# Splitting GpSimd's 2048-column subtraction of a weight unit into four of 512 columns

## The diff under test

GpSimd's subtraction of one unit is issued as consecutive pieces of 512 columns: four for a whole unit, two for the units that it shares with VectorE. Only the last piece raises the semaphore; the wait in front, the data and the result are the same.

```diff
             def lower(u, loop=None):
                 pool.wait_ge(sem["w_hi_done"], val(split_at, u, loop) + 1)
                 n = UNIT if loop else units[u].n // 2 if u in shared_lo else units[u].n
-                nc.gpsimd.tensor_tensor(w_lo[:, split_at[u] % 2, 0:n], raw[:, u % 2, 0:n],
-                                        w_hi[:, split_at[u] % 2, 0:n].bitcast(F32),
-                                        ALU.subtract).then_inc(sem["w_lo_done"], 1)
+                for part in range(0, n, 512):
+                    cols = slice(part, min(part + 512, n))
+                    ins = nc.gpsimd.tensor_tensor(w_lo[:, split_at[u] % 2, cols], raw[:, u % 2, cols],
+                                                  w_hi[:, split_at[u] % 2, cols].bitcast(F32), ALU.subtract)
+                ins.then_inc(sem["w_lo_done"], 1)
```

## What the kernel has to compute

```python
def reference(x, c, ctx, c_ctx, ada_w, ..., w_in, ..., w_up, w_down, mem_2, ..., w_in_2, ..., w_gate_up_2, w_down_2, norm_final_2):
    x = first_block(x, c, ctx, c_ctx, ...)     # Fourier mix + latent attention, then squared-ReLU MLP
    return second_block(x, mem_2, ...)         # gated delta net + band attention, memory attention, gated MLP

def sq_relu_mlp(h, w_up, w_down):              # in first_block
    return jnp.square(jax.nn.relu(h @ w_up)) @ w_down

# in second_block
    qa, ka, va, za, alpha, beta, qb, kb, vb, ga, gb = _split_cols(h @ w_in[l], IN_SPLITS)
    ...
    x = x + y @ w_o[l]
    x = x + _memory_xattn(rmsnorm_2(x, norm_xattn[l]), rmsnorm_2(mem, norm_mem[l]), w_mq[l], w_mkv[l], w_mo[l])
    gate, up = _split_cols(rmsnorm_2(x, norm_ffn[l]) @ w_gate_up[l], (D_FF_2, D_FF_2))
    x = x + (jax.nn.silu(gate) * up) @ w_down[l]
```

## Where the time went without the edit

| | before |
|---|---|
| time, median of 3 runs | 2428.72 us (2428.69 to 2430.9) |
| the profiled execution's own time | 2432.62 us, span 2430.8 us |
| TensorE matmul (PE) busy | 2295.5 us, 94% |
| VectorE (DVE) busy | 1006.0 us, 41% |
| ScalarE (ACT) busy | 826.0 us, 34% |
| GpSimd (POOL) busy | 768.6 us, 32%, in 210 instructions |
| DMA | 201.73 MB, mean 83 GB/s |
| the chain that ended last | PE 79%, DVE 7%, ACT 2%, POOL 2% of the span |

### Its profile

The page is one execution under the profiler, slowest core; times in us unless marked ns, Lnnn a source line. Parts: engine busy times, 40 slices in busy tenths (PEclk is TensorE's granted clock), DMA queues, the critical chain, the costliest instruction groups (busy, mean ns, idle before and its releaser), DMA issues.

```text
span 2430.8 us, 28920 instructions
## 1 busy us (share of the span) xinstructions
PE 2295.5 (94%) x11748; PEld 1870.4 (77%) x11748; DVE 1006.0 (41%) x1591; ACT 826.0 (34%) x1200; POOL 768.6 (32%) x210
## 2 busy tenths in 40 slices
PE   6999999979999979999999999999899899999998
PEld 3767778768888868979888888575688788788886
DVE  2445845552211247475665301615364345322102
ACT  3354443232322334242433423423323343222212
POOL 0322933333434423021120343030243323443432
PEclk9988999989999989999999999999899999999999
DMA  6412323513232222011110223121133222323231
GB/s 236 135 43 68 122 73 103 165 52 104 87 104 93 97 76 87 14 57 35 36 48 23 64 93 100 40 78 40 56 105 100 93 85 70 101 89 104 87 104 53
DMA packets 179907, 201.73 MB, mean 83 GB/s; under 512 B 3557, under 2 KB 170961, under 8 KB 179665
## 3 DMA queue, kind: packets, MB, share of 16 engines
q1 hardware_dynamic: 176848, 190.97, 24.3%
q10 hardware_dynamic: 2944, 9.15, 1.0%
HBM read 195.92 MB, written 4.19 MB: 82 GB/s over the span
## 4 chain that ended last, share of the span: by engine, by line
PE 79%; DVE 7%; issue 2%; ACT 2%; POOL 2%; DMA 1%; ACTq 0%; SPq 0%; DVEq 0%; POOLq 0%
PE ps L1914 19%; PE ps L1916 18%; PE ps L1915 18%; PE ps L2240 4%; PE ps L2014 3%; PE ps L2437 2%; PE ps L2428 2%; PE ps L2206 2%; POOL w_lo L650 2%; PE ps L2435 1%; PE ps L2202 1%; PE ps L2008 1%; PE ps L1961 1%; PE ps L1963 1%; PE ps L1962 1%
## 5 line engine op out<-in xcount | busy, mean ns | idle before, releaser
L650 POOL TENSOR_TENSOR w_lo<-raw,w_hi 128x2048 fp32r<-128x2048 f32 (+1 forms) x150 | 682.3, 4549 | 1458.6 <-ACT w_hi L723 1458.5
L1914 PE MATMUL ps<-h_hi,w_hi 128*128 128x512 f32 x1384 | 565.5, 409 | 23.0 <-POOL w_lo L650 8.5
L1916 PE MATMUL ps<-h_hi,w_lo 128*128 128x512 f32 x1384 | 547.1, 395 | 0.0
L1915 PE MATMUL ps<-h_lo,w_hi 128*128 128x512 f32 x1384 | 546.5, 395 | 0.0
L723 ACT ACTIVATE w_hi<-raw 128x2048 fp32r<-128x2048 f32 x150 | 285.7, 1904 | 407.6 <-PE ps L1916 397.9
L1914 PEld LDWEIGHTS ps<-h_hi,w_hi 128*128 128x128 f32 x1384 | 264.8, 191 | 99.4 <-issue 35.8
L1916 PEld LDWEIGHTS ps<-h_hi,w_lo 128*128 128x128 f32 x1384 | 264.4, 191 | 58.5
L1915 PEld LDWEIGHTS ps<-h_lo,w_hi 128*128 128x128 f32 x1384 | 265.1, 192 | 53.3 <-issue 1.8
L1447 DVE SCALAR_TENSOR_TENSOR score_b<-ps,bias_b 128x128 f32<-128x128 f32 (+1 forms) x64 | 31.4, 490 | 170.4 <-POOL bias_b L705 106.1
L1914 PE MATMUL ps<-g_hi,w_hi 128*128 128x512 f32 x256 | 101.0, 394 | 0.0
L1916 PE MATMUL ps<-g_hi,w_lo 128*128 128x512 f32 x256 | 100.4, 392 | 0.0
(11 more groups left out here) (383 smaller groups left out, 4053.3 us busy)
## 6 DMA issues: line engine op xcount, KB each, us to landing
raw<-w_in SPq DMA_DIRECT2D x48, 1024.0 KB, 5.2
raw<-w_down SPq DMA_DIRECT2D x27, 1024.0 KB, 5.0
raw<-ada_w SPq DMA_DIRECT2D x24, 1024.0 KB, 5.1
raw<-w_gate_up SPq DMA_DIRECT2D x22, 1024.0 KB, 5.1
raw<-w_up SPq DMA_DIRECT2D x16, 1024.0 KB, 5.4
raw<-w_mkv SPq DMA_DIRECT2D x8, 1024.0 KB, 5.4
raw<-w_out SPq DMA_DIRECT2D x4, 1024.0 KB, 5.4
raw<-w_a_out SPq DMA_DIRECT2D x4, 1024.0 KB, 5.2
```

The costliest lines, as they stand in the source:

```text
L650: nc.gpsimd.tensor_tensor(w_lo[:, split_at[u] % 2, 0:n], raw[:, u % 2, 0:n], w_hi[:, split_at[u] % 2, 0:n].bitcast(F32), ALU.subtract).the ...
L1914: T.matmul(out_, wh, hi, start=start, stop=False, skip_group_check=True)
L1915: T.matmul(out_, wh, lo, start=False, stop=False, skip_group_check=True)
L1916: return T.matmul(out_, wl, hi, start=False, stop=stop, skip_group_check=True)
```

## Measured

Run time stayed within half a per cent, down by 0.37%.

The kernel takes 2421.76 us (median of 7 runs, 2414.27 to 2423.83) against 2429.3 us before (median of 7 runs, 2426.8 to 2432.55). The ratio is 0.9963, 95% interval 0.9954 to 0.9972: faster by some 9.0 us (0.0037 x 2429.3); the medians lie 7.5 us apart. The prediction was 2420.5 us. The execution profiled after the change took 2423.8 us, one of the slower of the seven.

What follows compares the result with a forecast made beforehand. The prediction took TensorE, busy for 94% of the span, to bound the kernel; gains of some 19 us less 8 us of loss, put at about 10 and shaded to 8, gave 2420.5 us, range 2408 to 2433 us.

Steps and rivals of the forecast that it cites:

- a VectorE operation waits for one GpSimd instruction: VectorE operations beside a running lower half: 4.56 us for 512 columns; with 512-column pieces, a wait of at most about 1.4 us.
- A unit of 48 matmuls: Weight unit on TensorE: its 48 full matmuls were to keep TensorE for some 19 us.
- a longer lower half is mostly hidden: GpSimd's lower halves beside TensorE's weight units: finishing a microsecond later was to be mostly hidden.
- The sums of squares: Two sums of squares on VectorE, stretched beside GpSimd's lower halves: to give back about 3 us each.
- The memory softmax: Stretched VectorE operation in the memory softmax: to give back 3 us.
- Two softmax scalings of the first attention: Two stretched VectorE scalings in the first attention: to give back 2 us each.
- Convolutions and scalings of the delta output: Three convolutions and three scalings in the delta net: 1 us each, 6 us together, as each may meet the next piece.
- strongest rival: VectorE runs beside GpSimd pieces: engines alternate, only a loss of about 9 us remains, 2438 us; chance of slower 0.18.
- The cost on GpSimd: Nine lower-half pieces on the chain of waits: up to 1.0 us each, a loss of 6 to 9 us.
- 19 less 8: Whole kernel: some 19 us of gains less 8 us of loss, stated as about 10 us net, shaded to 8.

## Looking back

### Why the prediction was right in its sum, and where its terms missed

The main cause of the gain: at five places in the kernel a VectorE instruction sat out a whole 4.5 us subtraction of GpSimd's while TensorE stood waiting behind it (at four of them for that instruction itself, at the start of the kernel for a weight unit that came late because of it). With pieces of 512 columns the instruction sits out one piece. With only the five units split that run beside these places, the kernel took 2414.65 us against 2428.79 us before; with the other 145 split and these five whole it took 2440.93 us. With no unit split, and two of the five subtractions merely started after the sum beside them, it took 2420.08 us, and TensorE's two waits there fell from 8.0 to 4.1 us.

The Trainium skill, SBUF — State Buffer, section "Who interferes with whom", says that VectorE and GpSimd share a pair of ports which one instruction holds from its start to its end, while the other is fully blocked, and that a VectorE instruction with two inputs in SBUF contends with a GpSimd instruction that reads SBUF. By that rule the one that begins second gets on only after the first has ended, and the trace agrees: a sum of two tiles that began 0.47 us after a 4.50 us subtraction took 4.58 us, to 0.55 us after the subtraction's end, and beside pieces 1.35 us.

- **That a VectorE operation waits for one GpSimd instruction, and that splitting shortens this: right.** The sum of squares, 4.58 us before, became 1.35 us.
- **A unit of 48 matmuls was to keep TensorE for some 19 us: wrong, though nothing in the sum hangs on it.** That adds 48 durations of 0.39 us, which overlap. The matmuls start 0.23 us apart, and a unit takes some 11 us. That a longer lower half is mostly hidden held all the same: at most units the matmuls came no later.
- **The sums of squares were to give 3 us each: a little too much.** They gave 2.35 and 2.36 us. The sum behind the first one met the next piece and took 1.57 us, where it had taken 0.79 us.
- **The memory softmax was to give 3 us: right.** One matmul step there shortened by 3.23 us.
- **Two softmax scalings of the first attention were to give 2 us each: wrong.** They sit out other GpSimd instructions, the multiplications by the modulation's weights, which the change leaves whole. That a scaling is long was read from the chain without looking which instruction of GpSimd ran beside it. After the change:

```profile
291.31 3.61 POOL L670 TENSOR_TENSOR raw<-raw,silu_c 128x2048 f32<-128x2048 f32 x1
...
292.01 3.32 DVE L1460 TENSOR_SCALAR prob<-prob,at_stat 128x768 f32<-128x768 f32 x1
```

- **Convolutions and scalings of the delta output were to give 1 us each: wrong, this is where time was lost.** It is the mechanism that the prediction named as its strongest rival: VectorE has one instruction after another ready there, and the engines alternate piece by piece. Before, in the second of three pairs of the delta net, one scaling of 3.62 us was followed by convolutions of 0.48 and 0.75 us (4.85 us together); after, the three take 1.62, 1.50 and 1.67 us (4.79 us). TensorE's wait of 3.85 us became two of 1.49 and 2.20 us. Before:

```profile
1160.41 3.62 DVE L1782 TENSOR_TENSOR o_tok<-o_tok,o_stat 128x1024 f32<-128x1024 f32 x1
...
1164.09 1.34 PE L2014 MATMUL ps<-const,o_tok 128*128 128x128 f32 x8 [3.85 <-DVE o_tok L1782]
```

Behind the split wait the granted clock stayed at 1.2 GHz for 6.8, 10.2 and 10.2 us in the three pairs, where it had been 3.4 us in each, and the pairs lost 8.1 us in the profiled execution. With the three units beside these scalings whole and all others split, the clock was at 1.2 GHz for 3.4 us again in each pair and the kernel took 2416.57 us, against 2421.76 us with all split. In the second and the third pair every trace agrees with this, in the first the stay varied between 3.4 and 6.8 us either way. At the first of the shortened convolutions, from 970 to 1050 us, TensorE's matmuls came neither earlier nor later.

- **The cost on GpSimd was to be up to 1.0 us for each of nine units: about twice too much.** Four undisturbed pieces take 5.03 to 5.09 us where one instruction took 4.60 us, so three further instructions cost some 0.45 us. The prediction took the 1405 ns of an add of another group for a piece. On the path this cost about 0.4 to 1.3 us at each of five units, some 4 us in all where 8 were allowed for, the larger steps where VectorE also held GpSimd up.
- **Not foreseen, and gained:** the memory norm (its first lower half fell from 4.53 to 1.29 us and TensorE's longest wait there from 6.6 to 3.3 us, of which later pieces took back 1.6 us), and a wait of 2.47 us for the third unit at the very start, which vanished because the scalings before it ended 1.7 us sooner.

Some of the differences between single executions aren't the change's. The kernel with no unit split and two subtractions started later is the kernel before up to 500 us, yet its matmuls came 3.7 us earlier by then, most of it by the clock, and 3.3 us came off near 950 us, where its subtractions are those of before. So of what the changed kernel gained in the profiled execution, 3.9 of the 5.9 us in the first 200 us and the 3.3 us near 950 us are not put down to the change.

The sum came out within 2 us of the forecast by luck. Its arithmetic was rounded (19 less 8 is 11, not 10), 4 us at the first attention and 6 us in the delta net weren't there, and the clock took 8 us in the pairs; against this stood the gains at the start (2.5 us) and at the memory norm (1.7 us), a cost half as large, and the 7 us of clock elsewhere. In the profiled execution the steps that are traced to the change come to about nothing, some 12 us gained and 12 us lost. That the change makes the kernel faster is shown by the timed runs; term by term the 9 us are not accounted for, and why the clock was higher elsewhere is open. The narrower changes are nearly accounted for: about 11 of the 14 us with the five units split, and 7.7 of the 8.7 us with the two subtractions started later, are at the places named.

The strongest way to the other side, a loss of 9 us in all by alternation, was real in one part of the kernel: with the five units whole and all others split the kernel was 9 us slower than before by the ratio. But only 2.4 of the 9.7 us that its profiled execution lost were idle time of TensorE, and 7.0 us came by the clock, which the prediction did not have.

### What to carry to other kernels

When a VectorE instruction looks long in a trace, look at what GpSimd runs in the same microseconds: if it ends within its own undisturbed time after GpSimd's, its length is GpSimd's instruction. Then shorten or move only the GpSimd instructions that stand beside a VectorE operation on which TensorE waits; here five split units of 150 were worth 14 us, while splitting all the others cost 9 us or more. Where VectorE has a run of operations ready, pieces only spread the same delay over several of them (4.85 us for three before, 4.79 us after).

### What the runs showed of the hardware that was not expected

- Pieces on GpSimd and instructions on VectorE took turns where both had work: three VectorE instructions in a row took 1.62, 1.50 and 1.67 us, where the last two take 0.48 and 0.75 us undisturbed, and GpSimd's four pieces took 6.23 us instead of 5.06 us.
- VectorE instructions that read one operand from PSUM were not held: an update of the state ran in 0.61 us for two in the middle of GpSimd's 6.14 us. Nor was a reduction of one tile, which ran in 1.22 us inside a whole subtraction of 4.92 us.
- The same idle time of TensorE, 3.85 us in one wait or 3.69 us in two, was followed by different times at 1.2 GHz: 3.4 us against 10.2 us in the second pair. What decides this between 3.4, 6.8 and 10.2 us was not isolated.
